# The first gated units ahead of the tap matrices, and the second output projection directly behind the first, in a streaming-encoder block on eight cores

## The diff under test

In the first stage VectorE used to build the tap matrices 0 and 1 before the first gated unit, and 2 and 3 behind units 0 and 1; now matrix u comes behind unit u for u = 0 to 3. The wait for the constants `cb` and `cm` moves with matrix 0, the two loads swap places, and the wait for the sine tables moves behind the stage. At the end `mix(1)` moves from behind `ff1(0)` to directly behind `mix(0)`, ahead of `ff1(0)`; VectorE adds its residual (`res1`) for blocks 4 to 7 right behind `ln1(0)`, takes their statistics and normalization in pieces between the squarings of `ff1(0)`, and ScalarE casts them behind the last `relu` of that group. The waits of `mix` for its PSUM banks now hold for its first four groups too where tg > 0. The rest of the order stays.

```diff
@@ program_pool
+    po.dma_start(out=k.cb[:, :], in_=k.cblk[:, :]).then_inc(s["d_cb"], 16)
     po.dma_start(out=k.cm[:, :, 1024:1344], in_=k.dwl_in[:, :, :]).then_inc(s["d_cb"], 16)
-    po.dma_start(out=k.cb[:, :], in_=k.cblk[:, :]).then_inc(s["d_cb"], 16)
@@ program_pe
-            if i >= 4:
+            if tg or i >= 4:
                 pe.wait_ge(s["s_res1"], 8 * tg + i - 3)
...
+    mix(1)
     for tg in range(4):
         ff1(tg)
-        if tg < 3:
+        if 0 < tg < 3:
             mix(tg + 1)
         ff2(tg, 0)
         ff2(tg, 1)
@@ program_act
+    def cast(tb):
+        ac.wait_ge(s["s_ln1"], tb + 1)
+        if tb >= 2:
+            ac.wait_ge(s["d_h1T%d" % (tb % 2)], 16 * (tb // 2))
+        ac.copy(out=k.h1b[tb % 2][:, :], in_=k.h1[tb // 4 % 2][:, tb % 4, :]).then_inc(s["s_h1b"], 1)
...
-            if tg >= 1 and f % 6 == 2 and f // 6 < 4:
-                std(ln_place(2, 4 * (tg - 1) + f // 6))
-        if tg < 3:
+            if f % 6 == 2 and f // 6 < 4:
+                std(ln_place(2, 4 * (tg - 1) + f // 6) if tg else ln_place(1, 4 + f // 6))
+        if tg == 0:
+            for tb in range(4, 8):
+                cast(tb)
+        elif tg < 3:
             ln1(tg + 1)
@@ program_dve
-    ve.wait_ge(s["d_cb"], 32)
-    taps(0)
-    taps(1)
-
-    ve.wait_ge(s["s_trig"], 2)
     for u in range(2 * KC):
         glu(u)
+        if u == 0:
+            ve.wait_ge(s["d_cb"], 32)
+        if u < 4:
+            taps(u)
         if u >= 2:
             bias(2 * u - 4)
             bias(2 * u - 3)
-        if u < 2:
-            taps(u + 2)
         if 6 <= u < 10:
             taps(u - 2)
...
     ln1(0)
+    for tb in range(4, 8):
+        res1(tb)
     for tg in range(4):
         for f in range(32):
             hidden(tg, f)
 
-            if tg >= 1 and f % 3 == 2 and f // 3 < 9:
+            if f % 3 == 2 and f // 3 < 8:
                 i = f // 3
-                if i % 2 == 0 and i < 8:
-                    stats2(tg - 1, i // 2)
-                if i % 2 == 1:
+                if i % 2 == 0:
+                    if tg:
+                        stats2(tg - 1, i // 2)
+                    else:
+                        stats1(4 + i // 2)
+                elif tg:
                     normalize2(tg - 1, i // 2)
-        if tg < 3:
+                else:
+                    normalize1(4 + i // 2)
+        if 0 < tg < 3:
             ln1(tg + 1)
```

More of the change, by code:

```diff
@@ L1069, in ln1 @@
             if r >= 1:
[L1070 to L1073, removed]
+                cast(tb - 1)
     def relu(tg, f):
@@ L1251, in program_dve @@
     ve.wait_ge(s["s_consts"], 1)
+    ve.wait_ge(s["s_trig"], 2)
     ve.wait_ge(s["d_zd"], 128)
@@ L1370, in normalize, with res1, stats1, normalize1 @@
         ve.scalar_tensor_tensor(out=row, in0=row, scalar=mv[:, 3:4], in1=b, op0=ALU.mult, op1=ALU.add).then_inc(done, 1)
+    def res1(tb):
+        tg, r = tb // 4, tb % 4
+        ve.wait_ge(s["d_xo%d" % (tb % 2)], 16 * (tb // 2 + 1))
+        if tg >= 2:
+            ve.wait_ge(s["d_y%d" % r], 16 * (tg - 1))
+        for hf in range(2):
+            hs = slice(hf * 512, (hf + 1) * 512)
+            ve.wait_ge(s["s_mix"], 2 * tb + hf + 1)
+            mm = ve.scalar_tensor_tensor(out=k.h1[tg % 2][:, r, hs], in0=k.xo[tb % 2][:, hs], scalar=ALPHA,
+                                         in1=P8[:, 4 + (2 * r + hf + 2) % 4, :], op0=ALU.mult, op1=ALU.add)
+            mm.then_inc(s["s_res1"], 1)
+    def stats1(tb):
+        ve.wait_ge(s["s_res1"], 2 * tb + 2)
+        stats(ln_place(1, tb), k.h1[tb // 4 % 2][:, tb % 4, :])
+    def normalize1(tb):
+        normalize(ln_place(1, tb), k.h1[tb // 4 % 2][:, tb % 4, :], k.pr[:, 0:1024], k.pr[:, 1024:2048], s["s_ln1"])
     def ln1(tg):
@@ L1375, in ln1 @@
             if r < 4:
[L1376 to L1387, removed]
+                res1(4 * tg + r)
+                stats1(4 * tg + r)
             if r >= 1:
-                normalize(ln_place(1, 4 * tg + r - 1), k.h1[tg % 2][:, r - 1, :], k.pr[:, 0:1024], k.pr[:, 1024:2048],
-                          s["s_ln1"])
+                normalize1(4 * tg + r - 1)
     def res2(tg, hf, r):
```

## What the kernel has to compute

```
glu  = glu + b_glu;  ga, gb = split(glu, 2)
u    = ga * sigmoid(gb)
u    = causal_depthwise_conv(u, dw_kernel, dw_bias)       # 31 taps per channel
u    = silu(layer_norm(u, conv_ln_g, conv_ln_b))
conv = u @ w_pw2 + b_pw2
...                                                        # differential attention -> att, gates -> g
mixed = (g_att * att + g_conv * conv) @ w_out              # 1024 x 1024
h    = layer_norm(ALPHA * x + mixed, ln1_g, ln1_b)
ff   = square(relu(h @ w_ff1)) @ w_ff2                     # 1024 -> 4096 -> 1024
out  = layer_norm(ALPHA * h + ff, ln2_g, ln2_b)
```

## Baseline

| | |
|---|---|
| time before, median of 3 (range) | 1786.16 us (1783.08 to 1798.19) |
| the profiled execution: its time / its span | 1783.55 us / 1782.5 us |
| spans of the 8 cores | 1771.5 to 1782.5 us |
| TensorE busy | 1620.8 us, 91% of the span |
| VectorE / ScalarE / GpSimd busy | 53% / 46% / 25% |

### One profiled run, no edit

The page is one execution under the profiler, slowest core; times in us unless marked ns, Lnnn a source line. Parts: engine busy times, 40 slices in busy tenths (PEclk is TensorE's granted clock), DMA queues, the critical chain, the costliest instruction groups (busy, mean ns, idle before and its releaser), DMA issues.

```text
span 1782.5 us, 42459 instructions; the slowest of 8 cores (1771.5 to 1782.5 us)
## 1 busy us (share of the span) xinstructions
PE 1620.8 (91%) x15471; PEld 1028.1 (58%) x15584; DVE 940.2 (53%) x2465; ACT 827.4 (46%) x946; POOL 453.6 (25%) x961
## 2 busy tenths in 40 slices
PE   2998977889999999999999999989499999999997
PEld 0555665447777677767777777656144444444443
DVE  4547236736564655647566475633545265373534
ACT  1111111557777677667777777778131131231220
POOL 2123226824343433434333343310000000000000
PEclk9899989999999999999999999999799999999999
DMA  9455588013333523335233120381535456455541
GB/s 144 92 109 123 118 162 135 18 31 58 54 63 58 85 43 54 65 55 92 39 59 61 20 44 11 46 164 23 145 142 168 163 203 176 160 195 145 185 167 71
DMA packets 156298, 175.74 MB, mean 99 GB/s; under 512 B 120256, under 2 KB 133952, under 8 KB 147264
## 3 DMA queue, kind: packets, MB, share of 16 engines
q1 hardware_dynamic: 131520, 109.34, 23.5%
q0 software_dynamic: 24576, 63.68, 19.3%
HBM read 181.10 MB, written 34.60 MB: 121 GB/s over the span
## 4 chain that ended last, share of the span: by engine, by line
PE 76%; DVE 7%; DMA 6%; issue 6%; ACT 2%; POOL 1%; DVEq 0%; ACTq 0%; POOLq 0%; SPq 0%
PE P L796 14%; PE P L906 12%; PE P L839 11%; PE P L937 11%; PE P L820 7%; PE P L800 6%; PE P L703 5%; PE P L862 3%; PE P L765 2%; ACT PT L1028 2%; PE P L718 2%; DMA attT<-att 2%; DMA cb<-cblk 2%; PE P L926 2%; DMA xh_bf<-xhT 1%
## 5 line engine op out<-in xcount | busy, mean ns | idle before, releaser
L1028 ACT ACTIVATE PT<-P,cst 128x1024 bf16<-128x1024 f32 (+1 forms) x576 | 581.8, 1064 | 204.9 <-PE P L820 200.7
L839 PE MATMUL P<-VX,PT 128*128 128x129 bf16 x4352 | 308.6, 221 | 15.1 <-DVE PT L1283 10.7
L839 PEld LDWEIGHTS P<-VX,PT 128*128 128x128 bf16 x4352 | 279.2, 98 | 49.6 <-issue 20.3
L820 PE MATMUL P<-KQ 64*128 64x128 bf16 x4352 | 191.4, 218 | 20.5 <-ACT PT L1028 15.2
L1273 DVE CAST VX<-P 128x128 bf16<-128x128 f32 x256 | 74.5, 291 | 245.3 <-PE P L796 242.1
L796 PE MATMUL P<-wqkv,xo_bf 128*128 128x384 bf16 x1024 | 198.6, 329 | 4.5 <-DVE rb L1277 4.3
L1080 ACT ACTIVATE hr<-P,cst 128x512 f32<-128x512 f32 x128 | 86.4, 685 | 212.3 <-PE P L906 212.3
L598 POOL TENSOR_TENSOR kq<-ra,rb 128x64 bf16<-128x64 f32 (+1 forms) x256 | 113.1, 442 | 261.5 <-DVE rb L1277 261.2
L820 PEld LDWEIGHTS P<-KQ 64*128 64x128 bf16 x4352 | 130.8, 94 | 64.2 <-issue 29.1
L796 PE MATMUL P<-wqkv,xn 128*128 128x256 bf16 x1024 | 144.2, 277 | 9.0 <-DVE rb L1277 5.8
L906 PE MATMUL P<-h1T,W 128*128 128x512 bf16 x595 | 133.8, 383 | 18.4 <-DMA h1T<-h1b 17.7
(11 more groups left out here) (130 smaller groups left out, 2022.8 us busy)
## 6 DMA issues: line engine op xcount, KB each, us to landing
W<-wfb SPq DMA_DIRECT2D x39, 1024.0 KB, 4.8
Wb<-wfb SPq DMA_DIRECT2D x25, 1024.0 KB, 4.8
wfb<-w_ff POOLq DMA_DIRECT2D x16, 1024.0 KB, 8.8
xo<-xown POOLq DMA_DIRECT2D x16, 512.0 KB, 3.9
y<-h POOLq DMA_DIRECT2D x16, 512.0 KB, 3.0
wqkv<-w_qkv POOLq DMA_DIRECT2D x8, 768.0 KB, 8.1
ud<-ust SPq DMA_DIRECT2D x16, 320.0 KB, 2.4
U<-ud SPq DMA_DIRECT2D x16, 320.0 KB, 3.3
```

The costliest lines, as they stand in the source:

```text
L820: mm = pe.matmul(P8[:, 2 * b.buf + c, i * 128:(i + 1) * 128], KQ[64 * c:64 * c + 64, key_block(sl), :], KQ[64 * c:64 * c + 64, 3 * b.j + 1 ...
L839: mm = pe.matmul(P8[:, 4 + b.jj % 2, c * 129:(c + 1) * 129], pt[:, c, i * 128:(i + 1) * 128], k.VX[b.h % 2][:, sl, 0:129], start=(b.first ...
L1028: ac.activation(out=k.PT[b.n % NP][:, :, 0:n], in_=P8[:, 2 * b.buf:2 * b.buf + 2, 0:n], func=AF.Exp, bias=cst[:, 0:1], scale=0.125).then_i ...
```

## A guess before measuring

TensorE was taken to bound the kernel at both places, by idle time ending on VectorE or a DMA. The sum was 1786 - 11 (start) - 9.5 (end), about 1766 us, range 1756 to 1776.

## Timing with the edit

About level: a run takes 0.45% less time than it did.

The changed kernel takes 1784.99 us against 1787.86 us for the kernel before (medians of 20 runs each). The ratio of the runs that are compared is 0.9955, with a 95% interval of 0.9934 to 0.9976: about 8 us faster, where 20 were forecast. Runs in which a whole die ran at a lowered TensorE clock are left out of all ratios here, and the plain medians contain them.

The account below looks back on a forecast made before the run.

Parts of the forecast that it names:

- 14 us of `mix(1)`: End: its 64 matmuls, about 14 us, go into TensorE's 17.7 us wait for the first LayerNorm's rows.
- 3 us for a later `ff1(0)`: End: second half of `mix(1)` needs `res1` of blocks 4 and 5, runs to about 1289 us; `ff1(0)` starts 3 us later.
- 1.3 for a wait on the last relu: End: `ff2(0, 0)`, no longer screened by `mix`, waits about 1.3 us for the last relu.
- 9.7 us: End: gain of 14 - 3 - 1.3, about 9.7 us, from moving `mix(1)`.
- the first wait: Start: TensorE's 13.4 us wait for VectorE to free the first PSUM buffer, about 34.7 to 48.1 us, goes.
- counting the groups forward from 34.7 us: Start: counting matmul groups from 34.7 us puts the end of the second convolution's biases near 74.6 us.
- 74.6 us: Start: forecast end of the second convolution's biases, which ended at 85.6 us before; `xh_bf` load lands 11 us earlier.
- the 7 us of the forecast: Start: TensorE's wait for `xh_bf` grows to 7 us, from 4.5 us at most before.
- the 4.5 us that it started from: Start: TensorE's wait for `xh_bf` in the kernel before, taken as 4.5 us at most.
- 11 us less than before: Start: the `xh_bf` load lands 11 us earlier, not 13 to 16; gain carried on 11 us.
- The forecast's explanation of that load: Start: the fourth tap matrix stands ahead of the second convolution's biases; the squares and the `xh_bf` load follow on GpSimd.

Follow-up runs that it names:

- second measurement: The changed kernel once more, beside the kernel before, on another chip than the first four follow-up runs: ratio 0.9950 (0.9926 to 0.9975).
- first measurement: The changed kernel as first measured against the kernel before: 1784.99 against 1787.86 us, ratio 0.9955 (0.9934 to 0.9976).
- the first half alone: Kernel before plus only the start's reordering (gated units ahead of tap matrices, loads swapped, sine wait later), mix unmoved: ratio 0.9979 (0.9963 to 0.9996).
- the second alone: Kernel before plus only `mix(1)` directly behind `mix(0)`, its residual, statistics and casts in pieces; first stage unchanged: ratio 0.9957 (0.9937 to 0.9977).

## Looking back

### Why the prediction was right about the end and wrong by 12 us in all

The kernel went from 1787.86 to 1784.99 us in the medians, with a ratio of 0.9955 (0.9934 to 0.9976): some 8 us faster, where 1766 us, a gain of 20, was forecast.

**The end: right, with some luck.** The forecast put 14 us of `mix(1)` into TensorE's idle time ahead of `ff1(0)`, took off 3 us for a later `ff1(0)` and 1.3 for a wait on the last relu, and came to 9.7 us. On six cores at full clock, from `mix(0)` to `ff1(1)`, the change saved 10.0 us; with this half alone the mean span of the cores fell by 10.5 us (ratio 0.9957). The relu's wait was 1.3 us. Two sizes were off and cancelled: `ff1(0)` came 4.6 us later behind `mix(0)`, not 3, and the forecast had nothing for the 2.0 us that `ff1(0)` now saves (mean of the six cores), because TensorE no longer starts it behind a long pause (granted clock on core 0 0.66 from 1285.9 to 1291.5 us before, 1.00 from 1279 to 1285 us after).

**The start: the first wait went, but the step "counting the groups forward from 34.7 us" failed.** The forecast saw that the 13.4 us wait for the first PSUM buffer would go, and it went: TensorE's third group of matmuls starts 14.0 us earlier. It also saw that the second load of `xh_bf`, the input of the third group of unit 4, would eat a part. But it counted from there by the engines' own work and let convolution 0 start as soon as TensorE got to it. The input of that convolution is the tile U, which goes out to HBM and back, and this trip now begins 16 us earlier and falls into the preloads, which hold the DMA engines until about 56 us: 7.6 us for its write and 13.9 us for its read, instead of 2.7 and 3.0. TensorE waited 3.8 us on core 0 for it (3 to 5 us on the six cores). With 4 MB of the preloads held back until the tile had landed, this wait vanished and unit 3 began at 58.0 instead of 62.9 us.

Everything behind came later in turn, on core 0 as follows. The biases of the second convolution, which the load of `xh_bf` follows, were forecast to end at 74.6 us and ended at 79.6; the load was issued at 81.5 us. The wait for it was 6.1 us. That is near the 7 us of the forecast partly by luck: the 4.5 us that it started from belong to a later load, and this wait was 2.28 us before. It ended at 87.6 us, where 11 us less than before would have been 83.9, and the matmuls behind it ran slower for some microseconds, 3.57 us instead of 1.91. Six cores start unit 5 only 4.3 us earlier. So the gain of the start is 4 to 5 us, not 11; alone, this half took 3.9 us off the mean span (ratio 0.9979).

**The main cause of the missing gain is thus that the start's 14 us shrank to 4, where 11 were forecast, by two transfers that now end TensorE's waits: the tile U and the second load of `xh_bf`.** That it is these and not TensorE's work is shown by two runs that each moved loads and nothing else. With `xh_bf` issued ahead of the squares on GpSimd, the ratio fell to 0.9884 (0.9861 to 0.9907) and the mean span to 1760.1 us, 21.6 us below the kernel before and 8.5 below the change as it is. With the 4 MB of preloads held back, the ratio was 0.991 (0.9877 to 0.9943; three executions) and the mean span 1761.5 us, 19.5 us below the kernel before. The two together were not run. The start accounts for some 6 of the missing 12 us, on the mean core; the rest lies between the mean core and the slowest, which is told last.

**The forecast's explanation of that load was half right.** It held the fourth tap matrix, which VectorE builds ahead of the biases, for the delay. Putting the matrix behind them changed nothing (ratio 0.9948): the squares on GpSimd, which precede the load, then ran beside the matrix on VectorE and took 7.07 us for two, instead of 2.04. Together the two engines took 7.3 us, from 75.19 to 82.48 us, little less than the 7.6 us of one behind the other (5.56 and 2.04). The Trainium skill says in "SBUF — State Buffer", section "SBUF: two separate sides", that VectorE, with two inputs in SBUF, and GpSimd contend for one pair of ports, which one of them holds for a whole instruction; this trace agrees, with 7.07 us against 2.04 us.

**The slowest core got less than the mean.** With the change the mean span of the cores fell by 13.1 us and the slowest core's by 10.0 (second measurement); in the profiled execution six cores gained 14.7 us, while cores 6 and 7 ran at a granted clock of 0.77 to 0.81 from 90 to 225 us and ended 19 us behind them. Such a pair was in 9 of 15 executions of the first measurement: their slowest core was 1775 to 1789 us, and 1771.7 us in the mean of the six without. It was in 1 of 7 of the second measurement and in none of 36 executions of the kernel before, which are all from the later measurements (of the first there is a record by core for one execution of that kernel, without such a pair). With the first half alone (11 executions), the second alone (9), or the change with its loads or the tap matrix moved (17), there was none either. Whether the change makes such pairs more frequent, or the chips of the first measurement do, stays open. The second measurement comes to the same ratio, 0.9950, almost without them; there 7 of the 20 us that were forecast are missing on the mean core and 3 more on the slowest. Why the slowest core gains less than the mean there stays open too.

### What to carry to other kernels

When a wait is removed, follow the gain to the next thing that needs a transfer, and ask whether that transfer can move forward by as much: a tile that goes through HBM and back moves into the preloads, and a load that stands behind other work on its queue moves only as far as that work does (here 6.2 us, from 87.73 to 81.53). Count a stage forward by its loads and round trips first, and by the matrix engine's groups only between them. Issue a refill when its buffer comes free, not behind work that depends on another engine: that one line was worth 8.5 us here, about twice what the reordering at the start had brought.

### What the runs showed of the hardware

A small transfer in the middle of large preloads took more than four times its usual time: 13.9 us to landing for a read of U issued at 44.7 us, against 3.0 us for the same read before the change. With 4 MB of the preloads held back it took 3.9 us.

A granted clock that is neither of the two levels, 0.77 to 0.81 while TensorE was busy 41 to 45 of each 45 us from 90 to 225 us, was seen in the profiled execution on cores 6 and 7 alone, with 0.980 and 0.979 over the span on cores 4 and 5 of the same die. The Trainium skill, "TensorE: Matmul & The Clock Gate", section "Seeing it yourself", tells of a limiter that takes a whole die to 13/16 of the clock, 0.81. The size agrees (0.81 in the stretch from 180 to 225 us); the reach does not, since here it was two cores of four.
